# Low parts of the recurrence's weights on GpSimd instead of VectorE

### What does this kernel compute?

```python
def hgrn2_mixer(h, w_in, lb, gn_g, w_out):
    q, z_f, z_b, v, g = jnp.split(h @ w_in, 5, axis=-1)
    q = jax.nn.silu(q.astype(jnp.float32))
    ...
    logf = jnp.logaddexp(jnp.log(lb_h), jnp.log1p(-lb_h) + jax.nn.log_sigmoid(z2))
    k2 = (1 - lb_h) * jax.nn.sigmoid(-z2)
    out = _chunk_scan(q2, logf, k2, v2)
    ...
    o = o.reshape(b_sz, s_len, D_MODEL).astype(h.dtype) * jax.nn.silu(g)
    return o @ w_out
```

### Which lines change?

The predicate that names the pieces whose low parts GpSimd makes now holds for most pieces of the recurrence's input weights too. Those that begin at column 0, 1024, 2048 or 3072 (the three of the first head and the first of the values) stay with VectorE. Three other pieces of values and 29 of 128 columns move: 21 of seven heads and 8 of output gates. The waits of TensorE and of the loads follow the predicate.

```diff
         def by_pool(n):
 
             name, k0, c0, nc_ = plan.pieces[n]
-            return name == "conv_in" or name == "conv_out" and c0 < 512
+            return name == "conv_in" or name == "conv_out" and c0 < 512 or name == "hgrn_in" and c0 not in (0, 1024, 2048, 3072)
```

### What does the profiler show before the change?

One profiled execution on the slowest core, in us unless ns is written; L12 is line 12 of the kernel. 1 busy time (PEld: TensorE's weight loads), 2 busy tenths in 40 slices (PEclk: granted clock), 3 DMA queues, 4 the chain that ended last, 5 costly groups with the idle time before them and its releaser, 6 DMA issues.

```text
span 2094.2 us, 27543 instructions
## 1 busy us (share of the span) xinstructions
PE 2058.5 (98%) x11204; PEld 1666.2 (80%) x11204; DVE 1244.0 (59%) x1952; ACT 833.5 (40%) x1362; POOL 211.0 (10%) x183
## 2 busy tenths in 40 slices
PE   9999999999999999999999999999999999999998
PEld 7787987678878886666988888888878789888887
DVE  5566747446677777987644343476776766343443
ACT  5345544445323233225423232355464555232232
POOL 1321011010000004553000000100000010000002
PEclk9999999999999999999999999999999999999999
DMA  6313432026677772662242233221221232322331
GB/s 222 103 56 98 151 101 81 22 63 217 223 274 244 263 251 94 170 172 82 84 138 90 92 101 101 71 65 51 71 71 51 75 117 85 117 91 91 101 101 40
DMA packets 219710, 245.56 MB, mean 117 GB/s; under 512 B 9272, under 2 KB 205368, under 8 KB 213440
## 3 DMA queue, kind: packets, MB, share of 16 engines
q1 hardware_dynamic: 209360, 231.20, 34.0%
q10 hardware_dynamic: 10224, 12.61, 2.4%
HBM read 237.75 MB, written 3.78 MB: 115 GB/s over the span
## 4 chain that ended last, share of the span: by engine, by line
PE 86%; DVE 5%; ACT 4%; DMA 3%; issue 1%; POOL 0%; SPq 0%; ACTq 0%; DVEq 0%; POOLq 0%
PE bank L1456 24%; PE bank L1460 24%; PE bank L1464 24%; PE bank L1482 2%; PE bank L1490 2%; PE bank L1486 2%; DMA raw<-in_hgrn_in 1%; DVE wL L2086 1%; PE bank L1644 1%; PE bank L1594 1%; ACT wH L1712 1%; PE bank L1552 1%; PE bank L1529 1%; PE bank L1537 1%; PE bank L1577 1%
## 5 line engine op out<-in xcount | busy, mean ns | idle before, releaser
L1456 PE MATMUL bank<-hH,wH 128*128 128x512 f32 (+1 forms) x1768 | 639.1, 384 | 9.1 <-issue 4.7
L1464 PE MATMUL bank<-hL,wH 128*128 128x512 f32 (+1 forms) x1768 | 622.9, 374 | 0.0
L1460 PE MATMUL bank<-hH,wL 128*128 128x512 f32 (+1 forms) x1768 | 622.5, 374 | 0.0
L1712 ACT ACTIVATE wH<-raw 128x1024 fp32r<-128x1024 f32 (+1 forms) x376 | 333.9, 938 | 380.9 <-PE bank L1464 293.7
L2086 DVE TENSOR_TENSOR wL<-raw,wH 128x1024 fp32r<-128x1024 f32 (+1 forms) x340 | 380.4, 1157 | 127.2 <-ACT wH L1712 127.1
L1456 PEld LDWEIGHTS bank<-hH,wH 128*128 128x128 f32 x1768 | 325.2, 188 | 93.3 <-issue 21.3
L1464 PEld LDWEIGHTS bank<-hL,wH 128*128 128x128 f32 x1768 | 325.9, 188 | 60.6 <-DVE hL L2111 0.3
L1460 PEld LDWEIGHTS bank<-hH,wL 128*128 128x128 f32 x1768 | 326.1, 188 | 58.8 <-issue 1.9
L1456 PE MATMUL bank<-hidH,wH 128*128 128x512 f32 (+1 forms) x800 | 305.8, 382 | 1.9 <-ACT hidH L1876 1.9
L1460 PE MATMUL bank<-hidH,wL 128*128 128x512 f32 (+1 forms) x800 | 305.2, 381 | 0.0
L1464 PE MATMUL bank<-hidL,wH 128*128 128x512 f32 (+1 forms) x800 | 305.1, 381 | 0.0
(11 more groups left out here) (226 smaller groups left out, 2023.2 us busy)
## 6 DMA issues: line engine op xcount, KB each, us to landing
raw<-in_mlp SPq DMA_DIRECT2D x64, 1024.0 KB, 5.3
araw<-in_ada_w SPq DMA_DIRECT2D x48, 1024.0 KB, 5.1
raw<-in_w_ff SPq DMA_DIRECT2D x32, 1024.0 KB, 7.4
raw<-in_hgrn_in SPq DMA_DIRECT2D x32, 512.0 KB, 3.7
raw<-in_w_in SPq DMA_DIRECT2D x11, 1024.0 KB, 5.4
raw<-in_conv_in SPq DMA_DIRECT2D x16, 512.0 KB, 4.1
u<-conv_u ACTq DMA_DIRECT2D x24, 270.0 KB, 4.8
raw<-in_w_mv SPq DMA_DIRECT2D x4, 1024.0 KB, 6.3
```

Source lines behind the costliest of these rows:

```text
L1456: mm(out, wH[:, s, m:m + 128], xh[:, k, c], start=k == 0, stop=False)
L1460: mm(out, wL[:, s, m:m + 128], xh[:, k, c], start=False, stop=False)
L1464: i = mm(out, wH[:, s, m:m + 128], xl[:, k, c], start=False, stop=k == KB - 1)
L1712: do(wH[:, s, c], raw[:, r, c], ACT.Copy).then_inc(*s_whi.up(n, x))
```

### How fast was the old version?

| | |
|---|---|
| time, median of 3 | 2095.7 us (2094.18 to 2095.93) |
| profiled execution: its own time, span | 2096.01 us, 2094.2 us |
| TensorE matmul busy | 2058.5 us (98%) |
| TensorE weight load busy | 1666.2 us (80%) |
| VectorE busy | 1244.0 us (59%) |
| ScalarE busy | 833.5 us (40%) |
| GpSimd busy | 211.0 us (10%) |

### Did it help?

The edit cost 0.74% of the run time.

The changed kernel took 2111.03 us (median; 2107.61 to 2113.54) beside 2095.22 us for the kernel before: ratio 1.0074, 95% interval 1.0062 to 1.0085. It is 15.8 us slower. The profiled execution took 2107.61 us, the quickest of the four; its span of 2105.8 us is 11.6 us over that of before, so the trace shows about three quarters of the difference.

The account below looks back on a forecast made before the run. TensorE was taken to bound the kernel (98% busy), so only its stalls could be won back: 7.8 us shown plus smaller ones, 6 us to go. 2095.7 - 6 = about 2090 us, between 2082 and 2099; faster 0.52.

Parts of the forecast that it names:

- The collisions: Second block's recurrence: GpSimd's subtractions and VectorE's two-operand SBUF work slow each other, giving back 30 of 47 us.
- the relief: Second block's recurrence: 64 subtractions leave VectorE, about 40 us plus 7.5 us, nearly all off TensorE's path.
- the earlier loads: Recurrence's raw weight buffers: GpSimd subtracts once the high part is made, so loads start earlier; ScalarE stood 27.8 us.
- the 6 us: TensorE's stalls in the recurrence: of 7.8 us shown on VectorE's scan results and smaller stalls, 6 us go.
- The prediction's way to the other side: Scan's multiplications: collisions mostly there, some 0.1 us on each of 56 add about 6 us, 2102 us; slower 0.21.

### Why was the prediction wrong?

**The main cause.** GpSimd's subtraction and VectorE's operations with two operands from SBUF (the core's memory for operands) do not run side by side; the one that comes second is drawn out by up to nearly a whole instruction of the other. In the recurrence VectorE's multiplications of the scan are of that kind, and TensorE waits for them. Beside GpSimd subtractions of 128x1024 such a multiplication took up to 2.83 us in place of 0.69. TensorE's matmul queue waited 19.5 us in the recurrence, 18.5 of it on two of these multiplications, in place of 5.9 us with none on them. The collisions cost some 24 us, the relief of VectorE gave 8.5 us. Variants of the kernel show it, and the time goes with what TensorE's queue waited (all its waits in the recurrence, from each kernel's trace):

| the low parts of the recurrence's weights | time | TensorE's queue waited |
|---|---|---|
| GpSimd writes zeros, which reads nothing, and does not subtract | 2087.3 us | 1.0 us |
| as before, VectorE subtracts | 2095.2 us | 5.9 us |
| the change, GpSimd's subtractions cut into quarters | 2094.5 us | 5.9 us |
| only the six subtractions of 128x1024 on GpSimd | 2103.3 us | 11.2 us |
| only the 58 subtractions of 128x512 on GpSimd | 2104.7 us | 15.6 us |
| the change | 2111.0 us | 19.5 us |
| as before, and GpSimd subtracts as well, on buffers of its own | 2119.6 us | 24.3 us |

The Trainium skill states the mechanism ("SBUF — State Buffer", section "SBUF: two separate sides"): GpSimd shares a pair of SBUF ports with VectorE as an exclusive lock, held for a whole instruction, and a VectorE operation with two SBUF inputs meets it only against a GpSimd operation that reads SBUF. These runs agree on each part: 2.83 us beside whole subtractions, at most 1.23 us beside quarters (1.20 us before), 757 ns in the mean (756 before) beside GpSimd writing zeros.

**Right in kind, in size partly by luck: the relief.** The prediction said that VectorE's shorter queue and the earlier loads would take some 6 us from TensorE's stalls. The kernel in which GpSimd only writes zeros gained 8.5 us, and ScalarE's wait for raw weights fell from 27.8 to 1.4 us as said. But the 6 us were drawn from two waits of TensorE's weight loads on VectorE's results, and these hardly moved: 5.3 and 2.5 us before, 4.1 and 2.8 us in that kernel. What went were waits of the matmul queue, 5.9 to 1.0 us, the largest 3.0 us on ScalarE's work of the scan, which the prediction named as coming sooner but gave no number. How much of it is VectorE's queue and how much the loads was not separated.

**Missed in size: the collisions.** They were foreseen, from a place where two subtractions of GpSimd took 4.50 us in place of 2.54 beside VectorE work, and sized at 30 of 47 us of VectorE's relief. Measured, the relief was 39.5 us of VectorE's busy time (1244.0 us before, 1204.5 with zeros written) and the collisions took 41.3 us (1245.8 us with the change), 34.4 of it on the two multiplications.

**The step that failed: what they cost TensorE.** The prediction weighed collisions as busy time of VectorE, booked against its relief. It said that more of them would fall on the scan's own chain, and yet its sum, 2095.7 - 6, has no term for them on TensorE's path: they were put at nothing there without a reason. With TensorE waiting on them they cost the kernel some 24 us. The plan had spread the relieved subtractions out one at a time, and TensorE's weight loads waited only 5.3 us on the multiplication with them there. GpSimd subtracts when the high part is ready, and 36 of the 112 multiplications overlapped one of its subtractions. The prediction's way to the other side named just this, with some 0.1 us on each of 56 multiplications, 6 us and 2102 us. Measured were 0.29 and 0.33 us on each of 2 x 56, and not as an even toll: single ones lost 2 us, and TensorE stood for 2.94 us at one of them. The time came out 15.8 us above before, where that way gave 6 us above and the forecast 6 us below.

**Not priced: length.** With only the six subtractions of 128x1024 moved the kernel was 7.5 us slower than before, with only the 58 of 128x512 moved 8.9 us, both net of their relief. No term of the sum had the length of one instruction in it. The place that the prediction read showed it: two VectorE operations that take 1.28 us each in the median took 4.51 us beside two GpSimd subtractions of 1.27 us, so each lost about 1 us, most of one subtraction.

**Not priced: the clock.** After the 2.94 us that TensorE stood, its granted clock was 0.52 for a window of 5 us and 0.80 in the next, at most 3.4 us of the 11.6 us by which the traced execution was longer. With zeros written it was 1.00 in every window of 30 us of the recurrence, so this loss came with the collisions; but after another stop, of 2.56 us, it stayed at 1.00, and why is open. Over the whole program the mean clock of the change's four executions was 0.997, 0.996, 0.993 and 0.993, and they took 2107.6, 2110.3, 2113.5 and 2111.8 us: the longer ones, which were not traced, lost more of it.

### What carries over to other kernels?

Before moving elementwise work from VectorE to an idle GpSimd, look at what VectorE does meanwhile: where it works on two operands from SBUF that TensorE waits for, price the collision by the length of one GpSimd instruction, at the place where it is waited for, and not as a share of busy time. If the work must move, short instructions do far less harm: quarters of 128x128 and 128x256 brought the kernel from 2111.0 to 2094.5 us, which is level with the kernel before, so that here even they gain nothing. About how much such a move could gain is found by a run in which GpSimd only fills the buffers, here 2087.3 us.

### What did the runs show of the hardware?

A GpSimd fill of 128x512 (527 ns) left VectorE's two-operand multiplications at 757 ns, while a subtraction of that size, 1.27 us alone, took 1.48 us in the mean and drew them out to as much as 1.78 us. A VectorE multiplication with one of its two operands from PSUM was not drawn out: in the kernel with the subtractions added, six of them began within a GpSimd subtraction of 128x512 or 128x1024 and took 0.69 us at most, as without one. A VectorE operation on one tensor from SBUF with numbers was drawn out: 0.54 us became 1.52 us at two places of the changed kernel. Cutting the subtractions raised GpSimd's busy time from 100 to 162 us and still won back 16.6 us (2111.0 to 2094.5 us).
